# Own-token and branch products in split f32r, the merges of two branches moved among the key and value products, four weight buffers

## The chip, the cores and the metric

The kernel runs as one program on all 8 cores of one Trainium2 chip; every core works on its own 64 prompt tokens and its own sample stream of 16 tokens. The metric is the device time of the slowest core, in microseconds (us). Nothing is exchanged between the cores: each one computes the sums over the earlier tokens that it needs for itself.

## The reference, cut to what matters

One layer of a streaming encoder. The input rows are normalised and modulated (adaLN), multiplied with one wide matrix `w_in`, and its columns feed three recurrent branches:

```python
(z, xbc, dt_raw, gq, gk, gv, gr, glr, mq, mk, mv, mi, mf, mo, br) = jnp.split(h @ p['w_in'], idx, axis=-1)
...
y_a = _group_rmsnorm(y, SSD_GROUPS, p['ssd_norm'])                # SSD, gated by silu(z)
y_b = _group_rmsnorm(o, GLA_HEADS, p['gla_norm']) * silu(gr)      # GLA
y_c = _group_rmsnorm(sigmoid(mo + b_o) * hm, ML_HEADS, p['ml_norm'])  # mLSTM
g = jax.nn.sigmoid(br + p['b_branch']).reshape(bsz, length, 3, D_MODEL)
merged = (g[:, :, 0] * (y_a @ p['w_br_ssd']) + g[:, :, 1] * (y_b @ p['w_br_gla'])
          + g[:, :, 2] * (y_c @ p['w_br_ml']))
return merged @ p['w_out'], ...
```

Then follow a residual, a SwiGLU FFN (`w_ffn_gate`, `w_ffn_up`, `w_ffn_down`) and a second residual. The hidden width is 1024, the FFN's is 2816; all data is float32.

## The kernel before, in words

All weights stream through a ring of `RAW` = 3 buffers (`w_raw`) of 1 MB each: 124 chunks, each 256 columns of a matrix with all 1024 rows, in the order in which the program uses them. A `Load` (line 428) waits on SyncE's queue until its buffer is free.

There are two kinds of product. A plain float32 product reads `w_raw` itself; the profile records each of its matmuls as two. A split product takes the weights as the sum of two f32r tiles: ScalarE copies a half chunk into `w_hi` (line 452), VectorE subtracts it from the original into `w_lo` (line 457), and `three` (line 530, matmuls on lines 534 to 536) adds hi times hi, hi times lo and lo times hi. These two tiles have `SPLIT` = 2 slots. The split of a chunk waits until the product that used the slot last, two split chunks earlier, is done (line 450), and a product on split weights waits for both halves of `w_lo` (line 281). The raw buffer of a split chunk is free once `w_lo` is written; that of a plain one only after its product.

Split before were only the chunks that many tokens need: the convolved SSD columns, the keys and the values (`SPLIT_AT`, line 51). Their products run over 448 earlier tokens in four tiles and over the core's 80 own tokens (`OWN` = 80), five groups of 24 matmuls in `token_unit` (line 541), or in four half units in `conv_units` (line 813). The columns that only the own tokens need are plain: `own_unit` (line 490) for gq and mq, which come out with channels on the partitions, and `rows_unit` (line 503) for z, gr, mo, the twelve gate chunks br and the twelve chunks of the branch matrices. mo and br get their bias by one more product (line 511).

The order of the work is written out by hand. Each step of `plan` puts its instructions on the engines' queues in one pass, so the order of the steps is the order on every engine, and each engine takes its queue strictly from the front. The own-token products are a list of `fillers`, of which `fill(k)` takes k at chosen places (lines 1094 to 1100, 1226, 1233, 1422, 1748, 1786, 1815, 1837, 1930). Loads and splits are woven in at the end (lines 2110 to 2126): at the place of a chunk's load stands the split of the next split chunk, if it is at most two chunks ahead.

The convolution chunks go: four half units on TensorE, their copies on VectorE (lines 834 to 837), the taps for both blocks on VectorE (lines 852 and 855), SiLU on ScalarE (lines 890 to 892), transposes on TensorE (line 918). The normalised rows of a branch (`norm_rows`, line 1374) take squares on ScalarE, a root on GpSimd, a scaling on VectorE, transposes on TensorE (line 525) and a product with the gain on VectorE (line 1409). The merges of all three branches (lines 1964 to 1984) stand together after the last branch, ahead of `w_out` and the FFN (lines 2081 to 2093).

Of the kernel before, what the change touches and what calls it, by code (L numbers as in the profile page):

```python
# [24 lines left out]
P = 128  # L25
# [25 lines left out]
SPLIT_AT = [at for lo, hi in ((C_XBC, C_DT), (C_GK, C_GR), (C_MK, C_MI)) for at in range(lo, hi, CW)]  # L51
# [69 lines left out]
class Core:  # L121


    RAW, SPLIT = 3, 2
# [196 lines left out]
def layer(nc, c, ins, outs):  # L321
# [45 lines left out]
    gate_rows, bias_rows = sb("gate_rows", [P, 56]), sb("bias_rows", [16, CW])  # L367
# [8 lines left out]
    ya, yb, yc = own8("ya"), own8("yb"), own8("yc")  # L376
    z, gr, mo = [sb(name, [OWN, D]) for name in ("z", "gr", "mo")]
    ROOM = KT * OWN + WIDE - OWN

    def blocks(flat, n=KT):  # L380
        return flat[:, 0:n * OWN].rearrange("p (k t) -> p k t", k=n)

    def wide(flat):

        return lambda k: flat[:, k * OWN:k * OWN + WIDE]

    h_flat, mq_flat = [sb(name, [P, ROOM]) for name in ("h_own", "mq")]
    h_own, mq = blocks(h_flat), blocks(mq_flat)
    mk = x_cm
    br = front[0:OWN, 0:3 * D].rearrange("p (i c) -> p i c", i=3)  # L390
# [4 lines left out]
    m_tmp = front[0:OWN, 3 * D:3 * D + 2 * CW].rearrange("p (r c) -> p r c", r=2)  # L395
    hid_rows = front[0:OWN, 3 * D + 2 * CW:3 * D + 2 * CW + 3 * P].rearrange("p (r c) -> p r c", r=3)
    merged, post1, post2 = z, gr, mo
# [15 lines left out]
    def more_loads(sp):  # L413
        sp.dma_start(c.table[:, 2 * P:], ins["table"][:, 2 * P:]).then_inc(S("masks_in"), 16)
        sp.dma_start(vrow[:], ins["vrow"]).then_inc(S("vrow_in"), 16)
        var_u.taken(sp)
        for dst, name in ((w_gate, "w_gate"), (gate_rows[:], "gate_rows"), (bias_rows[:], "bias_rows")):
            sp.dma_start(dst, ins[name]).then_inc(S(name + "_in"), 16)
# [71 lines left out]
    def own_unit(n, engine, take, flat, waits=(), engine_waits=()):  # L490

        unit = Weighted(c, n, None, engine, None, waits, engine_waits)
        acc = unit.bank[:, 0:2 * WIDE].rearrange("p (b t) -> p b t", b=2)
        def products(pe):
            for b in range(2):
                last = product(pe, acc[:, b], lambda k: c.plain_part(n, k, slice(b * P, (b + 1) * P)), wide(flat), KT)
            return last
        unit.products = products
        unit.take = lambda eng: take(eng, acc[:, :, 0:OWN])
        add(unit)  # L500
        return unit

    def rows_unit(n, engine, take, own, waits=(), engine_waits=(), bias=None):

        unit = Weighted(c, n, None, engine, None, waits, engine_waits)
        acc = unit.bank[0:OWN, 0:CW]
        def products(pe):
            if bias is not None:
                pe.wait_ge(S("bias_rows_in"), 16)
                pe.wait_ge(S("table_in"), 16)  # L510
                pe.matmul(acc, ident[0:16, bias:bias + 1].to_broadcast([16, OWN]), bias_rows[:], start=True, stop=False)  # L511
            for k in range(KT):
                last = pe.matmul(acc, own[:, k, :], c.plain_part(n, k, slice(0, CW)), start=(k == 0 and bias is None),  # L513
                                 stop=(k == KT - 1))
            return last
        unit.products = products
        unit.take = lambda eng: take(eng, acc)
        add(unit)
        return unit

# [9 lines left out]
    def three(pe, out, lhs, rhs, steps, before=lambda k: None):  # L530

        for k in range(steps):
            before(k)
            pe.matmul(out, lhs(0, k), rhs(0, k), start=(k == 0), stop=False)  # L534
# [6 lines left out]
    def token_unit(n, lo, hi, engine, take, engine_waits=()):  # L541
# [3 lines left out]
        unit.products = lambda pe: three(pe, acc, lambda i, k: h[:, k, i, lo:hi],  # L545
                                         lambda i, k: c.part(w_parts[i], n, k, slice(0, CW)), KT)
        unit.take = lambda eng: take(eng, acc)
# [22 lines left out]
    def head_pool(pool):  # L570
        pool.memset(c_act[:], 0.0)
        pool.memset(h_flat[:, KT * OWN:ROOM], 0.0)
        pool.memset(power[:], -0.5)
        pool.memset(var[:], 1.0)
        pool.drain().then_inc(S("cleared"), 1)
# [188 lines left out]
    def h_pool(pool):  # L764

        pool.wait_ge(S("h_sample"), 1)
        for q in range(KT // 2):
            pool.wait_ge(S("h_quarter%d" % q), 1)
        pool.tensor_copy(blocks(h_flat), x[:, :, PRE:WIN]).then_inc(S("h_own"), 1)


# [22 lines left out]
    add(Do(pool=h_pool))  # L794
# [274 lines left out]
    def own_projection(dst, c0):  # L1069

        def take(act, acc):
            return act.activation(dst, acc, ACT.Copy)
        return lambda: own_unit(stream("w_in", c0), "act", take, h_flat, (on(c, "h_own"),))

    def rows_projection(dst, c0, func, engine_waits=(), bias=None):

        def take(act, acc):
            return act.activation(dst, acc, func, scale=1.0 if bias is None else 0.5)
        return lambda: rows_unit(stream("w_in", c0), "act", take, h_own, (on(c, "h_own"),), engine_waits, bias)

    ML_US = []
    pairs = lambda t, c0, n: [own_projection(t[:, 2 * i:2 * i + 2, :], c0 + i * CW) for i in range(n // 2)]
    silus = lambda t, c0: [rows_projection(t[:, i * CW:(i + 1) * CW], c0 + i * CW, ACT.Silu) for i in range(D // CW)]
    gates = lambda t, c0, waits, at: [rows_projection(t[:, i * CW:(i + 1) * CW], c0 + i * CW, ACT.Tanh, waits, at + i)
                                      for i in range(D // CW)]
    zs, grs, mos = silus(z, C_Z), silus(gr, C_GR), gates(mo, C_MO, [], 0)
    gqs, mqs = pairs(gq, C_GQ, GLA_H), pairs(mq, C_MQ, KT)

    brs = [u for i in range(3) for u in gates(br[:, i, :], C_BR + i * D, [lambda eng: [u.filled(eng) for u in ML_US[-1]]], 4 + 4 * i)]
    keep = {}  # L1090
    fillers = [(name, u) for name, us in (("z", zs), ("gq", gqs), ("gr", grs), ("mq", mqs), ("mo", mos), ("br", brs))
               for u in us]

    def fill(k):

        for _ in range(k):
            name, u = fillers.pop(0)
            keep.setdefault(name, []).append(u())
# [243 lines left out]
    fill(1)  # L1342
# [31 lines left out]
    def norm_rows(name, y, groups, before, after=lambda: None, between=lambda: None, scale=None, gate=None, dst=None, gain=None, junk=junk_rows):  # L1374
# [34 lines left out]
        return [turned_rows(y, range(4 * i, 4 * i + 4), "dve", lambda dve, acc, i=i: dve.tensor_tensor(  # L1409
# [837 lines left out]
```

## Time and profile before

| | |
|---|---|
| median of 3 runs | 826.29 us (826.12 to 846.29) |
| profiled execution | 822.96 us |
| its span (slowest core, core 3) | 821.4 us |
| spans of all cores | 809.7 to 821.4 us |
| TensorE busy (PE) | 745.5 us, 91% |
| VectorE busy (DVE) | 224.3 us, 27% |
| ScalarE busy (ACT) | 149.1 us, 18% |
| GpSimd busy (POOL) | 51.2 us, 6% |
| read from HBM | 135.20 MB |

All rows are of the slowest core, in microseconds from its first instruction. PE is TensorE, PEld its weight loads, SP SyncE; an arrow such as `bank<-w_hi,acts` gives output and inputs. Matmuls overlap each other, so a matmul's duration is longer than the step from one to the next; steps are taken here from start to start. What stands in brackets is idle time ahead of an instruction and who ended it.

### The profile page before, as it was taken

Reading aid. Unit: us, or ns where it says so; the run is one execution under the profiler, and the core shown is the slowest. Engines: PE = TensorE matmul, PEld = TensorE weight load, DVE = VectorE, ACT = ScalarE, POOL = GpSimd, SP = SyncE. Lnnn points to the kernel's source line nnn. Section 1 sums busy time; section 2 is a strip of 40 time slices with the busy share of each in tenths; the row PEclk is TensorE's granted clock in tenths of the full one; section 3 lists DMA queues with packets and bytes.
Section 4 is the critical chain, followed back from the end, with each engine's and each line's share of the span. In section 5 each row is a group of like instructions: output and inputs, shape, how many; then the busy total and the mean of one; then the engine's idle time right before and its main releaser. Section 6 shows DMA issues by size and latency. Waiting matters only on the chain.

```text
span 821.4 us, 13021 instructions; the slowest of 8 cores (809.7 to 821.4 us)
## 1 busy us (share of the span) xinstructions
PE 745.5 (91%) x4656; PEld 560.3 (68%) x4656; DVE 224.3 (27%) x469; ACT 149.1 (18%) x333; POOL 51.2 (6%) x70
## 2 busy tenths in 40 slices
PE   1659989999999899999999999999999959889895
PEld 0348576989878688999798979765655525445452
DVE  2253654535424433231133121112202131000001
ACT  2031555210311122221211030101000011000001
POOL 0351010001200200000020000000000000000000
PEclk9959779999999899999999999999999978999998
DMA  8961243345822443325206253245455655989893
GB/s 252 316 226 58 103 155 130 130 156 189 278 101 97 154 142 118 121 89 202 103 2 228 97 192 116 103 155 195 163 205 205 235 174 178 257 279 283 247 311 100
DMA packets 21026, 140.61 MB, mean 171 GB/s; under 512 B 2901, under 2 KB 3301, under 8 KB 4582
## 3 DMA queue, kind: packets, MB, share of 16 engines
q1 hardware_dynamic: 20966, 139.78, 50.3%
q8 instruction: 41, 0.67, 0.3%
q14 instruction: 19, 0.16, 0.1%
HBM read 135.20 MB, written 4.57 MB: 170 GB/s over the span
## 4 chain that ended last, share of the span: by engine, by line
PE 80%; DMA 9%; DVE 3%; ACT 2%; issue 2%; POOL 1%; DVEq 1%; POOLq 0%; SPq 0%; ACTq 0%
PE bank L513 14%; PE bank L467 14%; PE bank L534 11%; PE bank L536 11%; PE bank L535 11%; DMA w_raw<-in_weights 9%; PE bank L1956 5%; PE bank L599 3%; PE bank L1923 1%; PE bank L511 1%; PE bank L1824 1%; PE bank L1857 1%; POOL front L721 1%; PE bank L1602 1%; PE bank L1622 1%
## 5 line engine op out<-in xcount | busy, mean ns | idle before, releaser
L534 PE MATMUL bank<-w_hi,acts 128*112 128x256 f32 (+1 forms) x560 | 162.8, 291 | 0.8 <-DVE w_lo L457 0.8
L535 PE MATMUL bank<-w_lo,acts 128*112 128x256 f32 (+1 forms) x560 | 158.0, 282 | 0.0
L536 PE MATMUL bank<-w_hi,acts 128*112 128x256 f32 (+1 forms) x560 | 158.0, 282 | 0.0
L534 PEld LDWEIGHTS bank<-w_hi,acts 128*112 128x112 f32 (+1 forms) x560 | 95.7, 171 | 9.9 <-issue 9.6
L535 PEld LDWEIGHTS bank<-w_lo,acts 128*112 128x112 f32 (+1 forms) x560 | 95.9, 171 | 1.1 <-issue 0.7
L536 PEld LDWEIGHTS bank<-w_hi,acts 128*112 128x112 f32 (+1 forms) x560 | 95.9, 171 | 0.0
L467 PE MATMUL bank<-w_raw,gla_qk 128*80 128x256 f32 x352 | 82.3, 391 | 12.0 <-DMA w_raw<-in_weights 9.1
L513 PE MATMUL bank<-w_raw,h_own 128*80 128x256 f32 x384 | 90.5, 392 | 0.0
L467 PEld LDWEIGHTS bank<-w_raw,gla_qk 128*80 128x80 f32 x352 | 53.0, 155 | 42.3 <-issue 22.2
L513 PEld LDWEIGHTS bank<-w_raw,h_own 128*80 128x80 f32 x384 | 57.8, 154 | 31.9 <-issue 10.2
L457 DVE TENSOR_TENSOR w_lo<-w_raw,w_hi 128x1024 fp32r<-128x1024 f32 (+1 forms) x42 | 48.7, 1199 | 91.0 <-ACT w_hi L452 91.0
L534 PE MATMUL bank<-acts,w_hi 128*128 128x264 f32 (+2 forms) x176 | 54.6, 311 | 12.0 <-DVE acts L753 8.6
L452 ACT ACTIVATE w_hi<-w_raw 128x1024 fp32r<-128x1024 f32 (+1 forms) x42 | 41.0, 1023 | 80.6 <-DMA w_raw<-in_weights 51.9
L535 PE MATMUL bank<-acts,w_hi 128*128 128x264 f32 (+2 forms) x176 | 53.8, 306 | 0.0
L536 PE MATMUL bank<-acts,w_lo 128*128 128x264 f32 (+2 forms) x176 | 53.5, 304 | 0.0
L599 PE MATMUL bank<-w_raw,c_act 128*32 128x256 f32 x384 | 30.4, 440 | 24.9 <-DMA w_raw<-in_weights 24.9
L534 PEld LDWEIGHTS bank<-acts,w_hi 128*128 128x128 f32 (+1 forms) x176 | 35.9, 204 | 14.0 <-issue 13.3
L1956 PE MATMUL bank<-w_raw,front 128*80 128x512 f32 x88 | 39.7, 594 | 2.3 <-DMA w_raw<-in_weights 1.6
L2073 DVE TENSOR_TENSOR front<-front,bank 80x128 f32<-80x128 f32 x22 | 6.2, 284 | 120.8 <-ACT front L2067 120.8
L535 PEld LDWEIGHTS bank<-acts,w_hi 128*128 128x128 f32 (+1 forms) x176 | 36.1, 205 | 0.7
L536 PEld LDWEIGHTS bank<-acts,w_lo 128*128 128x128 f32 (+1 forms) x176 | 36.0, 205 | 0.7
L599 PEld LDWEIGHTS bank<-w_raw,c_act 128*32 128x32 f32 x384 | 11.4, 119 | 36.1 <-issue 31.5
(360 smaller groups left out, 774.7 us busy)
## 6 DMA issues: line engine op xcount, KB each, us to landing
w_raw<-in_weights SPq DMA_DIRECT2D x123, 1024.0 KB, 6.2
front<-in_x SPq DMA_DIRECT2D x2, 1056.0 KB, 9.1
ml_s<-in_s_mlc SPq DMA_DIRECT2D x1, 1024.0 KB, 11.2
out_ssd<-states SPq DMA_DIRECT2D x1, 1024.0 KB, 9.9
out_gla<-gla_s SPq DMA_DIRECT2D x1, 1024.0 KB
out_mlc_p<-states SPq DMA_DIRECT2D x2, 512.0 KB
out_mlc_s<-ml_s SPq DMA_DIRECT2D x2, 512.0 KB
table<-in_table SPq DMA_DIRECT2D x1, 741.0 KB, 8.4
```

The source lines that it names most:

```text
L452: act.activation(c.hi[:, self.no % c.SPLIT, w], c.whole(self.n)[:, w], ACT.Copy).then_inc(c.hi_done, 1)
L457: dve.tensor_tensor(c.lo[:, self.no % c.SPLIT, w], c.whole(self.n)[:, w], c.hi[:, self.no % c.SPLIT, w].bitcast(F32), ALU.subtract).then_i ...
L467: last = pe.matmul(out, lhs(k), rhs(k), start=(k == 0), stop=(k == steps - 1))
L511: pe.matmul(acc, ident[0:16, bias:bias + 1].to_broadcast([16, OWN]), bias_rows[:], start=True, stop=False)
L513: last = pe.matmul(acc, own[:, k, :], c.plain_part(n, k, slice(0, CW)), start=(k == 0 and bias is None), stop=(k == KT - 1))
L534: pe.matmul(out, lhs(0, k), rhs(0, k), start=(k == 0), stop=False)
L535: pe.matmul(out, lhs(0, k), rhs(1, k), start=False, stop=False)
L536: last = pe.matmul(out, lhs(1, k), rhs(0, k), start=False, stop=(k == steps - 1))
L599: last = pe.matmul(c.psum[c.ADA][32 * j:32 * (j + 1), 0:CW], c_act[:, 2 * self.q + k, :], w[:, k, j * CW:(j + 1) * CW], start=(self.q + k ...
L721: last = eng.tensor_scalar(x[:, k, 0:SEQ], x[:, k, 0:SEQ], a1[:, k, 0:1], mod[:, k, 0:1], ALU.mult, ALU.add)
L1602: last = pe.matmul(bank[SEG[s], cols], q_run[:, h, SEG[s]], gla_s[:, s, h, :], start=False, stop=True)
L1956: last = pe.matmul(c.psum[c.HELD[half]][0:OWN, :], self.lhs[:, k, :], w[:, k, half * 512:(half + 1) * 512], start=(self.first and k == 0), ...
```

## The change

Every chunk of `w_in` and of the three branch matrices is now split, 42 chunks more than before; only the adaLN, `w_out` and FFN chunks stay plain. `own_unit` and `rows_unit` are gone. The own tokens' products are `token_unit`s on the split input `h` and give rows; gq and mq go from rows through a `stage` tile and two transposes into their old layout. The bias of mo and br becomes two f32r matmuls on a split copy of the bias rows. The branch outputs are written as a hi and a lo part (`TurnedGain`: four small ScalarE and four small VectorE instructions for each half in place of one VectorE product), and `merge_unit` multiplies them. The gate and the merge of a quarter stand side by side (`gate_and_merge`); the SSD ones are placed after each of the four GLA value chunks, the GLA ones among the mLSTM key and value chunks; the mLSTM merges stay ahead of `w_out`. The weight ring has four buffers. To make room, ya, yb, yc, mo, h_own and two thirds of br are no longer held.

```diff
-SPLIT_AT = [at for lo, hi in ((C_XBC, C_DT), (C_GK, C_GR), (C_MK, C_MI)) for at in range(lo, hi, CW)]
...
-    RAW, SPLIT = 3, 2
+    RAW, SPLIT = 4, 2
...
-        if what[0] == "small" or what[0] == "w_in" and what[1] in SPLIT_AT:
+        if what[0] in ("small", "w_in", "w_br_ssd", "w_br_gla", "w_br_ml"):
...
+        def act(self, act):
+            ...
+            for i, b in enumerate(self.blks):
+                last = act.activation(y_own[:, b, 0, :], self.acc[:, i, :], ACT.Copy, scale=self.gain[:, b:b + 1])
+            last.then_inc(S("y_hi"), 1)
+        def dve(self, dve):
+            dve.wait_ge(S("y_hi"), self.no)
+            for i, b in enumerate(self.blks):
+                last = dve.scalar_tensor_tensor(y_own[:, b, 1, :], self.acc[:, i, :], self.gain[:, b:b + 1],
+                                                y_own[:, b, 0, :].bitcast(F32), ALU.mult, ALU.subtract)
...
+        def products(pe):
+            if gate is not None:
+                pe.wait_ge(S("bias"), 1)
+                one = pick[:, gate:gate + 1].to_broadcast([16, hi - lo])
+                pe.matmul(acc, one, bias[:, 0, :], start=True, stop=False)
+                pe.matmul(acc, one, bias[:, 1, :], start=False, stop=False)
+            return three(pe, acc, lambda i, k: h[:, k, i, lo:hi], lambda i, k: c.part(w_parts[i], n, k, slice(0, CW)), KT,
+                         first=gate is None)
+    def merge_unit(n, take, waits=(), engine_waits=()):
+        unit.products = lambda pe: three(pe, acc, lambda i, k: y_own[:, k, i, :],
...
-    ya_us = norm_rows("ya", z, 2, on(c, "ya_gated"), lambda: fill(1), ada, dst=ya, gain="ssd_norm")
+    ya_us = norm_rows("ya", z, 2, on(c, "ya_gated"), ada, ada, gain="ssd_norm")
...
+    fill(2, ssd_merges)
...
+    fill(1, br_mls)
+    fill(1, mos)
+    fill(2, gla_merges)
...
-    yc_us = norm_rows("yc", ..., lambda: fill(1), lambda: fill(1), ...)
+    yc_us = norm_rows("yc", ..., lambda: steps(3), lambda: steps(2), ...)
-    while fillers:
-        fill(1)
-        steps(2)
```

In the diff `act` and `dve` belong to `TurnedGain` and `products` to `token_unit`. `ssd_merges` is filled after each of the four GLA value chunks; `br_mls` after the first mLSTM state, after mk chunks 1 and 3 and among the mLSTM outputs; `mos` four times among these; `gla_merges` after the second mLSTM state, after mk chunk 2 and among the mLSTM value chunks.

The first place is ScalarE's queue around the third convolution chunk of the SSD inputs (chunk 20, `w_in` column 1536). `mid` holds the convolution's sums; the four products behind it are gr's. Before:

```order
L890 ACTIVATE mid<-mid 128x448 [waits conv_sum]
L891 ACTIVATE x_cm<-mid 128x64
L892 ACTIVATE x_cm<-mid 128x16
L1078 ACTIVATE gr<-bank 80x256 [waits unit_full]
L951 ACTIVATE states<-bank 128x256 [waits unit_full]
L452 ACTIVATE w_hi<-w_raw 128x1024 [waits weights_in0,unit_full]
L452 ACTIVATE w_hi<-w_raw 128x1024
L1078 ACTIVATE gr<-bank 80x256 [waits unit_full] x2
```

In the changed kernel:

```order
L908 ACTIVATE mid<-mid 128x448 [waits conv_sum]
L909 ACTIVATE x_cm<-mid 128x64
L910 ACTIVATE x_cm<-mid 128x16
L445 ACTIVATE w_hi<-w_raw 128x1024 [waits weights_in2,unit_full]
L445 ACTIVATE w_hi<-w_raw 128x1024
L1114 ACTIVATE gr<-bank 80x256 [waits unit_full]
L969 ACTIVATE states<-bank 128x256 [waits unit_full]
L445 ACTIVATE w_hi<-w_raw 128x1024 [waits weights_in3,unit_full]
L445 ACTIVATE w_hi<-w_raw 128x1024
```

The split of gr's next chunk (buffer 2) is new and stands behind the SiLU of the convolution, which waits for VectorE's taps; before, the only split there was that of the next convolution chunk.

The second place is ScalarE's queue ahead of the first convolution chunk of the SSD inputs (chunk 13). Lines 1106 and 1109 before, 1173 and 1176 in the changed kernel, are the exponentials and logarithms of GLA's gates. Before:

```order
L1063 ACTIVATE late<-late 128x2x16
L452 ACTIVATE w_hi<-w_raw 128x1024 [waits weights_in1,unit_full]
L452 ACTIVATE w_hi<-w_raw 128x1024
L1078 ACTIVATE z<-bank 80x256 [waits unit_full]
L1106 ACTIVATE front<-front 112x512 [waits bank_free1,bank_free2,bank_free3,bank_free4,bank_free5]
L1106 ACTIVATE front<-front 112x512 x3
```

In the changed kernel:

```order
L1081 ACTIVATE late<-late 128x2x16
L445 ACTIVATE w_hi<-w_raw 128x1024 [waits weights_in0,unit_full]
L445 ACTIVATE w_hi<-w_raw 128x1024
L1114 ACTIVATE z<-bank 80x256 [waits unit_full]
L1173 ACTIVATE front<-front 112x512 [waits bank_free1,bank_free2,bank_free3,bank_free4,bank_free5]
L1173 ACTIVATE front<-front 112x512 x3
L1173 ACTIVATE rs<-rs 80x512
L1176 ACTIVATE front<-front 112x512 x4
L1176 ACTIVATE rs<-rs 80x512
L445 ACTIVATE w_hi<-w_raw 128x1024 [waits weights_in1,unit_full]
L445 ACTIVATE w_hi<-w_raw 128x1024
```

Where the convolution chunk's split stood (buffer 1) there is now that of z's second chunk (buffer 0), and the convolution chunk's split has moved behind all the exponentials and logarithms.

The third place is ScalarE's queue after the first GLA value chunk: `gvo` is the last piece taken of that chunk, `gla_s` a state, `stage` a gate. Before:

```order
L1337 ACTIVATE gvo<-bank 80x256 [waits unit_full]
L1488 ACTIVATE mid<-bank 128x320 [waits unit_full,ssd_over]
L1510 ACTIVATE late<-bank 128x480 [waits unit_full,la]
L1472 ACTIVATE gla_s<-bank 128x256 [waits unit_full]
L452 ACTIVATE w_hi<-w_raw 128x1024 [waits weights_in2,unit_full]
L452 ACTIVATE w_hi<-w_raw 128x1024
```

In the changed kernel:

```order
L1404 ACTIVATE gvo<-bank 80x256 [waits unit_full]
L445 ACTIVATE w_hi<-w_raw 128x1024 [waits weights_in2,unit_full]
L445 ACTIVATE w_hi<-w_raw 128x1024
L1145 ACTIVATE stage<-bank 80x256 [waits unit_full]
L445 ACTIVATE w_hi<-w_raw 128x1024 [waits weights_in3,unit_full]
L445 ACTIVATE w_hi<-w_raw 128x1024
L1555 ACTIVATE mid<-bank 128x320 [waits unit_full,ssd_over]
L1577 ACTIVATE late<-bank 128x480 [waits unit_full,la]
L1539 ACTIVATE gla_s<-bank 128x256 [waits unit_full]
```

Two splits stand now between the value chunk and the work on GLA's scores: the merge's (buffer 2), which needs the slot that the value chunk used and has the gate's product alone to be made in, and the next value chunk's.

## Rows read from the trace of the kernel before

**Rows 1.** The page, parts 1 and 2: busy time, and the granted clock in 40 slices.
```profile
PE 745.5 (91%) x4656; PEld 560.3 (68%) x4656; DVE 224.3 (27%) x469; ACT 149.1 (18%) x333; POOL 51.2 (6%) x70
...
PEclk9959779999999899999999999999999978999998
```

**Rows 2.** Windows: length, then busy time of PE, PEld, DVE, ACT, POOL, clock, DMA share, GB/s.
```profile
123.00:224.00 101.00, 100.43 (x709) 86.42 (x708) 46.90 (x101) 28.04 (x62) 12.05 (x22) 1.00 0.51 174
```

**Rows 3.** The chain that ended last: start, length, what.
```profile
473.53 0.58 PE bank L511 x2
474.12 3.61 PE bank L513 x16
...
576.25 3.41 PE bank L1870 x29
...
593.93 10.52 PE bank L513 x48
```

**Rows 4.** Timeline of TensorE, own-token tile of a value chunk: start, duration.
```profile
334.45 0.28 PE L534 MATMUL bank<-w_hi,acts 128*80 128x256 f32 x1
...
336.46 0.28 PE L536 MATMUL bank<-w_hi,acts 128*80 128x256 f32 x1
```

**Rows 5.** Timeline of TensorE, two plain mq chunks.
```profile
206.11 7.28 PE L467 MATMUL bank<-h_own,w_raw 128*128 128x96 f32 x64
```

**Rows 6.** Timelines of TensorE, VectorE and ScalarE behind the third SSD convolution chunk.
```profile
174.71 3.62 PE L513 MATMUL bank<-w_raw,h_own 128*80 128x256 f32 x16
178.16 1.89 PE L467 MATMUL bank<-front,mid 112*128 112x256 f32 x8
...
186.80 1.04 PE L918 MATMUL bank<-table,mid 128*112 128x128 f32 x8
...
179.22 2.47 DVE L855 SCALAR_TENSOR_TENSOR mid<-mid,vec 128x531 f32<-128x531 f32 x3
...
182.41 0.20 ACT L892 ACTIVATE x_cm<-mid 128x16 f32<-128x16 f32 x1
```

**Rows 7.** Timelines of ScalarE and TensorE: one chunk from split to product.
```profile
220.34 2.00 ACT L452 ACTIVATE w_hi<-w_raw 128x1024 fp32r<-128x1024 f32 x2 [5.32 <-DMA w_raw<-in_weights]
...
224.21 0.34 PE L534 MATMUL bank<-w_hi,acts 128*112 128x256 f32 x1 [0.78 <-DVE w_lo L457]
```

**Rows 8.** Timelines ahead of and in the first SSD convolution chunk.
```profile
88.03 8.87 PE L513 MATMUL bank<-w_raw,h_own 128*80 128x256 f32 x32
...
103.47 0.56 PE L534 MATMUL bank<-acts,w_hi 128*128 128x264 f32 x1 [1.62 <-DVE w_lo L457]
...
110.70 0.36 PE L534 MATMUL bank<-acts,w_hi 128*128 128x264 f32 x1 [1.75 <-ACT z L1078]
...
99.59 2.00 ACT L452 ACTIVATE w_hi<-w_raw 128x1024 fp32r<-128x1024 f32 x2 [0.21 <-issue]
...
108.05 0.61 ACT L1109 ACTIVATE rs<-rs 80x512 f32<-80x512 f32 x1
...
112.24 0.42 DVE L1116 TENSOR_SCALAR la_own<-la_own 80x512 f32<-80x512 f32 x1
```

**Rows 9.** Groups by shape: transposes of z's rows, with idle time ahead of them.
```profile
L525 PE MATMUL bank<-table,z 80*128 80x80 f32 x24 | 3.8, 306 | 11.2 <-DVE z L2039 8.2 <-DVE z L1403 3.0
```

**Rows 10.** Timelines: an adaLN chunk; last mLSTM head taken, gain columns after it.
```profile
308.15 1.07 PE L599 MATMUL bank<-w_raw,c_act 128*32 128x256 f32 x16
...
563.00 0.48 DVE L1829 TENSOR_SCALAR mid<-bank,late 80x256 f32<-80x256 f32 x1 [5.63 <-PE bank L1824]
...
572.67 0.35 DVE L1910 SCALAR_TENSOR_TENSOR sums<-mod,vec 128x16 f32<-128x16 f32 x3
```

**Rows 11.** Timeline of TensorE in the FFN, a product behind a wait.
```profile
712.23 5.34 PE L467 MATMUL bank<-w_raw,gla_qk 128*80 128x256 f32 x16 [2.35 <-DMA w_raw<-in_weights]
```

**Rows 12.** Waits in the FFN: us in total, times, longest.
```profile
PE bank L467 <- DMA w_raw<-in_weights: 9.1, 6, 2.3
```

**Rows 13.** Windows: the middle of the FFN, columns as in rows 2.
```profile
738.00:787.00 49.00, 43.52 (x168) 24.22 (x168) 2.27 (x8) 3.18 (x16) 0.00 (x0) 1.00 0.90 276
```

More of the change, by code:

```diff
@@ L488, in joined @@
         return dve.tensor_reduce(dst, acc.rearrange("p b s t -> p b t s"), AX, ALU.add)
[L490 to L519, printed above, removed]
     def turned_rows(rows, blks, engine, take, waits=(), engine_waits=()):
@@ L1081, in layer @@
-    ML_US = []
[L1082 to L1086, printed above, removed]
@@ new lines, in stage_slot, with turned_projection, go, turn_it @@
+    def stage_slot():
+        no = len(stage_users)
+        free = (stage_users[no - 2],) if no >= 2 else ()
+        return stage[:, no % 2 * CW:(no % 2 + 1) * CW], free
+    def turned_projection(name, dst, c0):
+        def go():
+            rows, free = stage_slot()
+            got = token_unit(stream("w_in", c0), PRE, WIN, "act", lambda act, acc: act.activation(rows, acc, ACT.Copy), free)
+            def turn_it():
+                made = turned_rows(rows, range(2), "dve", lambda dve, acc: dve.tensor_copy(dst, acc), (got.taken,))
+                keep.setdefault(name, []).append(made)
+                turned.append(made)
+            turned = []
+            turns_due.append(turn_it)
+            stage_users.append(lambda eng: turned[0].filled(eng))
+        return go
@@ L1100, in layer, with fill @@
+    keep = {}
+    fillers = zs + gqs + grs + mqs
+    ssd_merges = [f for q in range(4) for f in gate_and_merge(0, q)]
+    gla_merges = [f for q in range(4) for f in gate_and_merge(1, q)]
+    def fill(k, queue=None):
+        queue = fillers if queue is None else queue
+        for _ in range(k):
+            due = turns_due[:]
+            del turns_due[:]
+            queue.pop(0)()
+            for turn_it in due:
+                turn_it()
     fill(1)
@@ L1372, in layer, with norm_rows @@
     junk_rows, junk_low = mid[0:OWN, 1984:1984 + D], mid[0:OWN, 960:960 + D]
-    def norm_rows(name, y, groups, before, after=lambda: None, between=lambda: None, scale=None, gate=None, dst=None, gain=None, junk=junk_rows):
+    def norm_rows(name, y, groups, before, after=lambda: None, between=lambda: None, scale=None, gate=None, free=(), gain=None, junk=junk_rows):
         per = D // groups
@@ L1899, in ml_store @@
         return Do(sp=go)
[L1901 to L1902 removed]
+    yc_us = norm_rows("yc", yc_rows, 4, lambda eng: [on(c, "yc_gated")(eng)] + [u.taken(eng) for u in yb_us], lambda: steps(3), lambda: steps(2),
+                      scale=den, free=(lambda eng: merge_us[7].filled(eng),), gain="ml_norm", junk=junk_low)
     ada_turn(5)
```

191 lines of the change are left out of this document (114 added, 77 removed).

## The prediction

> **What bounds the kernel now.** I read the page first: TensorE is busy 91% of the span, the next engine 27%, and the granted clock is almost everywhere the upper level of 2.4 GHz [rows 1]. Then windows by stage: from 123 to 224 us TensorE works 100.43 of 101.00 us [rows 2]. There the order on TensorE alone sets the time: a shorter product is a gain, and a wait that TensorE did not have is a loss of its whole length. Only in the FFN does it wait for weights: 9.1 us in six waits [rows 12], with the DMA engines at a share of 0.90 [rows 13]. Last I read the timelines around each new split, since an engine takes its queue from the front and the place of a split is part of the change.
>
> The sum is made against the profiled execution, 822.96 us; the median of the runs is 3.3 above it. About 2%, 16.5 us, is what a measurement of this kernel can tell from no change.
>
> **(a) Products on TensorE: -33.1.** A plain rows product of a chunk takes 10.52 / 3 = 3.5 us from start to start, 0.58 + 3.61 = 4.19 with its bias [rows 3]; a gq or mq chunk 7.28 / 2 = 3.6 [rows 5]. A split own-token product has 24 matmuls at (336.46 - 334.45) / 17 = 0.118 us [rows 4], so 2.83, and 3.07 with two bias matmuls. Twenty chunks without bias, less the first two z that (c) prices, are 18 x 0.67 = 12.1. Sixteen with bias are 16 x 1.12 = 17.9. Six gq and mq, with 0.25 for their turns, are 6 x 0.52 = 3.1. The steps are measured ones; bounds -29 to -34.
>
> **(b) Splits behind the SSD convolutions: +27.1.** From the start of a split on ScalarE to its first product are 224.21 - 220.34 = 3.87 us [rows 7]. In the third convolution zone, the own product behind the chunk starts at 174.71, but SiLU is through only at 182.41 + 0.20 = 182.61, after the taps at 179.22 [rows 6]. The next own chunk's split now stands behind that SiLU, so its product can start at 186.48. TensorE has until then one split product and the state's 1.89: 174.71 + 2.83 + 1.89 = 179.43. It idles 7.05. Before, three plain products filled this time. The second zone is alike. The first has the gates' prefix products in front, I take 4.5; the fourth has one more short product in a row, 8.5. Together 27.1. A rows product cannot pass the split, and a split cannot pass SiLU: bounds 20 to 30.
>
> **(c) The start: +4.5.** Before, z0 and z1 ran as one 8.87 us piece from 88.03, and ScalarE split the first SSD convolution chunk at 99.59 [rows 8]. Now z1's split has that place; z1 runs at about 103.5. The convolution chunk's split comes after the logarithms (108.05 + 0.61), and its `w_lo` after VectorE's part of them (112.24 + 0.42) [rows 8]: first product near 112.66 + 2.7 = 115.4. Four half units at 2.9 end at 127.1, against 122.6 now, where three of the four ran from 110.70. Bounds 2 to 7.
>
> **(d) Short products in a row: +22.5.** With two slots a split may start when the product two chunks earlier is done, so it has one product as its cover: 3.87 + 0.2 for the semaphore against 2.83 to 3.07, a wait of 1.0 where two short products follow each other. In the GLA and mLSTM stretch I count, from the order and these durations, five such waits at 1.0 (5.0); three SSD merges at 1.4, two splits at 1.9 and one at 2.4 with a state copy ahead of them on ScalarE (10.4); mk2 and mv2 at 1.6 and 0.6, and five of 0.25 (3.45); the last two mLSTM merges at 1.85 (3.7). Where a big product of five groups stands between, nothing is lost. Bounds: 0, if something I take for short covers it, and 30.
>
> **(e) Norms: +6.8.** The root of ya was covered by one filler of about 3.6, now by an adaLN chunk of 1.07 [rows 10]: the wait of 3.0 [rows 9] grows by 2.6. At yc, VectorE takes the last head at 563.00 and reaches the gain columns at 572.67, ready at 573.6 [rows 10]: a chain of 10.6. The hi and lo parts of yc and the mLSTM steps taken in between put about 2 on it, and TensorE has as cover the steps' 3.41 [rows 3], and some 5 more: 10.6 + 2 - 8.4 = 4.2. Bounds 0 to 10.
>
> **(f) The clock: +6.8.** After 2.35 us idle, a product in the FFN took 5.34 in place of the usual 3.61 [rows 11, 3]: 1.7 lost, with the grant at the half level. The four idles of (b) are longer; 4 x 1.7. The short ones of (d) I put at nothing. Bounds 0, and 17 if the waits of (d) do it too.
>
> The Trainium skill ("TensorE: Matmul & The Clock Gate", section "HAM oscillation — how this bites in real kernels") says that bursts of matmuls with waits between them put the array back to half rate at each wait. The trace agrees at that one place [rows 11]. By this rule the waits of (d) would cost their share of clock too; that is rival 3.
>
> **(g) Four buffers: -8.** FFN: of the 9.1 waited [rows 12] and the 1.7 lost to the clock I give back 6, since 276 GB/s at a share of 0.90 is 307 at full share, and a fourth buffer lends one chunk, 1 MB, about 3.4 us at that rate, twice over the stretch. TensorE being later ahead of the FFN leaves the buffers full. At the head, 2 for an earlier load. Bounds 0 and -13, all of the 10.8 and the head's.
>
> The Trainium skill ("HBM Reference", section "Specifications (TRN2)") gives each core some 358 GB/s when both of a pair stream. This trace stays under it, at 307 [rows 13]; by the page's figure all of the FFN's waits would go and the term would be -13.
>
> **(h)** More takes of the mLSTM steps on VectorE before the mixing root: +1, bounds 0 to 3. TensorE's other new work, transposes for gq and mq, is in (a); ScalarE's 42 splits at 2.0 us [rows 7] are 84 us more on an engine with 149 busy, which is no bound by itself: 233 of 820.
>
> **Sum:** -33.1 + 27.1 + 4.5 + 22.5 + 6.8 + 6.8 - 8 + 1 = +28. 823 + 28 = 851 for a profiled execution, 854 for the median.
>
> **Rivals.**
> 1. *The splits are covered, the products count (faster).* ScalarE and VectorE are idle most of the time [rows 1], and the convolution's chain might give way. Then -33.1 - 8 and nothing else: 826.3 - 41.1 = 785, up to 805 with a part of the waits. Against it: rows 6 and the order of ScalarE's queue in the first place shown. Chance 0.10.
> 2. *Only the long waits come (no change).* (b), (c) and (f) as forecast, but (d) covered (e) half so, and the FFN's waits all gone: -33.1 + 27.1 + 4.5 + 6.8 + 3.4 - 13 = -4, about 822; 815 to 841 with parts of (d) and (e). For it: one chunk's load and copies end at places I could only place to half a microsecond, and (d) is many small terms of one kind. Chance 0.22.
> 3. *The clock falls in the short waits too (slower still).* The ten or so waits of 1.4 to 2.4 cost a further 1.0 on average, and the load side gives nothing since the DMAs are near their share [rows 13]: 854 + 10 + 8 = 872. It decides as soon as waits of 1.5 us bring the half level. Chance 0.12.
> The forecast itself turns on (b) and (d): from 22 us of waits on, what (a) and (g) bring beyond (c), (e), (f) and (h) is used up.
>
> **How the numbers follow.** Forecast 0.56, at 854, its own range 842 to 866. Rivals 0.10, 0.22, 0.12. Faster by over 2% (below 809.8): 0.10. Slower (above 842.8): the forecast but for 0.03 of it, and rival 3: 0.65. Within 2%: 0.25. The range of 8 in 10 leaves out rival 1 and half of rival 3: 820 to 870.
>
> **What would show it.** Right: on TensorE four idles of 4 to 8 us ahead of a `w_hi` own product, ended by VectorE's `w_lo`, in the four convolution zones; the third convolution chunk's successor 18.5 us after it in place of 13.2; the first convolution chunk's products near 115; per GLA value chunk two or three waits for `w_lo` of 1 to 2.4; the FFN's waits for DMA at 3 to 5; TensorE's busy time near 715. Wrong: own products that follow one another without idle time through the zones (then rival 1), a stretch of values and merges with less than 8 us of waits for `w_lo` (rival 2), or products of 24 matmuls at much over 0.118 each after short waits (rival 3).

## The result, and the profile after

The changed kernel took 872.75 us in the median (871.61 to 873.3, 4 runs). Beside the kernel before on the same chip its ratio was 1.056 (95% interval 1.054 to 1.059): clearly slower. The forecast was 854 with a range of 820 to 870. On two later chips the same kernel took 859.1 and 857.6 us, ratios 1.041 (1.039 to 1.043) and 1.038 (1.031 to 1.045). The difference between 873 and 859 goes with a stretch of low clock on some of the cores, which is told below.

The page of the changed kernel, parts 1 and 2, as in [rows 1]:

```profile
PE 752.3 (86%) x4908; PEld 599.1 (69%) x4908; DVE 329.0 (38%) x578; ACT 236.9 (27%) x443; POOL 53.7 (6%) x68
...
PEclk9778688898778878899999999999987696999998
```

TensorE does not get less busy (745.5 before, 752.3 now), though 42 products got shorter: the clock row says why, it is below 9 over most of the first half of the span. And 871.5 - 752.3 = 119 us are idle, against 821.4 - 745.5 = 76. The waits of TensorE, in total, times and longest:

```profile
PE bank L533 <- DVE w_lo L450: 48.6, 19, 11.5
...
PE bank L487 <- DVE z L2100: 5.5, 1, 5.5
PE bank L460 <- DMA w_raw<-in_weights: 3.4, 2, 1.8
PE bank L2001 <- DVEq L1989: 3.2, 1, 3.2
PE bank L507 <- DVE z L1472: 2.8, 1, 2.8
PE bank L614 <- DVE turned_mod L623: 2.6, 1, 2.6
PE bank L548 <- DVE w_lo L450: 2.6, 3, 1.1
```

51.2 us in 22 waits are for `w_lo`, the second half of a split. Before there were 2.4 in two. The waits for weights in the FFN fell from 9.1 [rows 12] to 3.4. Where the long ones are, in the timeline of TensorE (idle time ahead in brackets):

```profile
100.90 0.47 PE L533 MATMUL bank<-w_hi,acts 128*80 128x256 f32 x1 [11.47 <-DVE w_lo L450]
...
142.18 0.47 PE L533 MATMUL bank<-w_hi,acts 128*80 128x256 f32 x1 [4.46 <-DVE w_lo L450]
...
171.44 0.47 PE L533 MATMUL bank<-w_hi,acts 128*80 128x256 f32 x1 [6.95 <-DVE w_lo L450]
...
204.53 0.47 PE L533 MATMUL bank<-w_hi,acts 128*80 128x256 f32 x1 [6.95 <-DVE w_lo L450]
...
240.27 0.47 PE L533 MATMUL bank<-w_hi,acts 128*80 128x256 f32 x1 [7.06 <-DVE w_lo L450]
...
399.75 0.32 PE L533 MATMUL bank<-w_hi,y_parts 128*80 128x256 f32 x1 [1.14 <-DVE w_lo L450]
```

The first is z's second chunk, the next four are the second own-token product of each convolution zone, the last is one of the short ones ahead of a merge. The third zone again, on ScalarE; it answers to [rows 6]:

```profile
199.93 0.58 ACT L908 ACTIVATE mid<-mid 128x448 f32<-128x448 f32 x1 [2.18 <-DVE mid L873]
200.41 0.24 ACT L909 ACTIVATE x_cm<-mid 128x64 f32<-128x64 f32 x1
200.56 0.20 ACT L910 ACTIVATE x_cm<-mid 128x16 f32<-128x16 f32 x1
200.67 1.99 ACT L445 ACTIVATE w_hi<-w_raw 128x1024 fp32r<-128x1024 f32 x2
```

The split starts the moment SiLU is through, and its product starts at 204.53, 3.86 us later, as [rows 7] gave. And behind this idle time the products themselves are slow:

```profile
206.93 0.42 PE L535 MATMUL bank<-w_hi,acts 128*80 128x256 f32 x1
207.14 0.42 PE L533 MATMUL bank<-w_hi,acts 128*80 128x256 f32 x1
...
208.22 0.28 PE L533 MATMUL bank<-w_hi,acts 128*80 128x256 f32 x1
208.34 0.28 PE L534 MATMUL bank<-w_lo,acts 128*80 128x256 f32 x1
```

From one start to the next are 0.21 us up to 207.8 and 0.12 after that: the granted clock at 1.2 GHz, then at 2.4.

Last, two cores of this one run, windows 260 to 300 us, core 0 and core 2 (columns as in [rows 2]):

```profile
260.00:300.00 40.00, 36.15 (x315) 30.52 (x313) 16.94 (x24) 4.13 (x9) 5.32 (x3) 0.99 0.26 90
```

```profile
260.00:300.00 40.00, 40.00 (x297) 34.92 (x296) 13.14 (x22) 6.53 (x13) 0.00 (x0) 0.81 0.22 78
```

Core 2 is busy all the time and gets through less, at a grant of 0.81, a level between the two. It ended at 871.5 us and core 0, without this stretch, at 852.3.

### The profile page after: what moved, and what is told of

The parts are those of the page before. It is cut to its first block, busy times and chain, and to the rows that moved or that the text cites. A ratio compares the mean times of both kernels' runs of the same rounds, so it can differ in the third digit from the quotient of the medians.

```text
span 871.5 us, 13929 instructions; the slowest of 8 cores (850.0 to 871.5 us)
## 1 busy us (share of the span) xinstructions
PE 752.3 (86%) x4908; PEld 599.1 (69%) x4908; DVE 329.0 (38%) x578; ACT 236.9 (27%) x443; POOL 53.7 (6%) x68
## 4 chain that ended last, share of the span: by engine, by line
PE 72%; DVE 9%; DMA 6%; issue 5%; ACT 4%; DVEq 1%; POOL 1%; SPq 0%; ACTq 0%; POOLq 0%
PE bank L533 15%; PE bank L535 13%; PE bank L534 13%; PE bank L460 12%; DMA w_raw<-in_weights 6%; PE bank L2031 5%; DVE w_lo L450 5%; ACT w_hi L445 2%; PE bank L614 2%; DVE mid L873 2%; PE bank L2001 2%; PE bank L1935 1%; PE bank L1902 1%; POOL front L736 1%; DVEq L872 1%
## 5 line engine op out<-in xcount | busy, mean ns | idle before, releaser
L533 PE MATMUL bank<-w_hi,acts 128*112 128x256 f32 (+1 forms) x800 | 242.2, 303 | 43.4 <-DVE w_lo L450 41.2
L534 PE MATMUL bank<-w_lo,acts 128*112 128x256 f32 (+1 forms) x800 | 235.7, 295 | 0.0
L535 PE MATMUL bank<-w_hi,acts 128*112 128x256 f32 (+1 forms) x800 | 235.3, 294 | 0.0
L450 DVE TENSOR_TENSOR w_lo<-w_raw,w_hi 128x1024 fp32r<-128x1024 f32 (+1 forms) x126 | 150.5, 1235 | 126.9 <-ACT w_hi L445 126.5
L533 PEld LDWEIGHTS bank<-w_hi,acts 128*112 128x112 f32 (+1 forms) x800 | 140.8, 176 | 62.1 <-issue 62.0
L445 ACT ACTIVATE w_hi<-w_raw 128x1024 fp32r<-128x1024 f32 (+1 forms) x126 | 124.9, 1040 | 86.3 <-PE bank L535 55.2
L534 PEld LDWEIGHTS bank<-w_lo,acts 128*112 128x112 f32 (+1 forms) x800 | 141.4, 177 | 1.1 <-issue 1.0
L535 PEld LDWEIGHTS bank<-w_hi,acts 128*112 128x112 f32 (+1 forms) x800 | 140.9, 176 | 0.0
L533 PE MATMUL bank<-acts,w_hi 128*128 128x264 f32 (+2 forms) x176 | 53.6, 304 | 9.4 <-DVE acts L768 8.9
L534 PE MATMUL bank<-acts,w_hi 128*128 128x264 f32 (+2 forms) x176 | 52.8, 300 | 0.0
L1402 ACT ACTIVATE front<-bank 112x256 f32<-112x256 f32 x32 | 12.3, 385 | 86.7 <-PE bank L535 86.7
L533 PE MATMUL bank<-w_hi,y_parts 128*80 128x256 f32 x96 | 28.1, 293 | 7.8 <-DVE w_lo L450 7.1
```

The costliest lines, as they stand in the source:

```text
L445: act.activation(c.hi[:, self.no % c.SPLIT, w], c.whole(self.n)[:, w], ACT.Copy).then_inc(c.hi_done, 1)
L450: dve.tensor_tensor(c.lo[:, self.no % c.SPLIT, w], c.whole(self.n)[:, w], c.hi[:, self.no % c.SPLIT, w].bitcast(F32), ALU.subtract).then_i ...
L533: pe.matmul(out, lhs(0, k), rhs(0, k), start=(k == 0 and first), stop=False)
L534: pe.matmul(out, lhs(0, k), rhs(1, k), start=False, stop=False)
L535: last = pe.matmul(out, lhs(1, k), rhs(0, k), start=False, stop=(k == steps - 1))
L1402: us = tiles(lambda j: token_unit(n, j * TJ, (j + 1) * TJ, "act", lambda act, acc: act.activation(ring[:, j, :], acc, ACT.Copy), free), be ...
```

## The experiments

The runs came in four sets, each on one chip with its own runs of the kernel before: e1 to e4, e5 to e8, e9 to e12, e13 to e16. Ratios are to before on the same chip.

**e1: the second own-token split ahead of the second block's taps.** In the four convolution zones the `Do` of taps and SiLU is cut in two and the next split goes between.

```diff
-        add(Do(pool=go_pool, dve=go_dve, act=go_act))
+        add(Do(pool=go_pool, dve=lambda dve: go_dve(dve, (0,))))
+        add(Early())
+        add(Do(dve=lambda dve: go_dve(dve, (1,)), act=go_act))
```

> The changed kernel with one thing moved: in the four convolution zones the split of the second own-token chunk stands between the convolution's taps of its two blocks, no longer behind SiLU. Theory A (the long idles of TensorE in these zones cost their own length, and it is after them that the granted clock falls, in the zones and for a long stretch behind them): the four idles of 25.4 us shrink to about 1.5 each, so -20, and the clock comes back with them, -30 or more: 872 - 50 = 815 to 825. Theory B (the clock falls for another reason, more f32r products and more work on ScalarE and VectorE): only the idle time goes, 872 - 20 = 850, and the stretch 240 to 400 us still shows 0.8 on most cores.

Measured 856.5 us, 1.036 (1.034 to 1.039). Beside the 859 that the changed kernel takes on a chip without the low stretch, this is 2.6 us, not 20, and even that is not shown, since the two stand on different chips and the intervals of their ratios touch (1.034 to 1.039 here, 1.039 to 1.043 in e9). The edit did what it says, and the idle time moved on. TensorE in the third zone:

```profile
199.63 0.32 PE L536 MATMUL bank<-w_hi,acts 128*80 128x256 f32 x1 [1.88 <-DVE w_lo L450]
...
207.51 0.47 PE L536 MATMUL bank<-w_hi,acts 128*80 128x256 f32 x1 [3.32 <-DVE w_lo L450]
```

The second product waits 1.9 in place of 7, and now the third waits 3.3, since its split stands behind the SiLU that this edit made later. On VectorE the row of work is unbroken: taps, `w_lo`, taps.

```profile
196.92 2.35 DVE L450 TENSOR_TENSOR w_lo<-w_raw,w_hi 128x1024 fp32r<-128x1024 f32 x2
199.19 0.55 DVE L873 TENSOR_SCALAR mid<-mid,vec 128x531 f32<-128x531 f32 x1
199.82 2.46 DVE L876 SCALAR_TENSOR_TENSOR mid<-mid,vec 128x531 f32<-128x531 f32 x3
```

I read this as one chain too many for the zone's length with two slots, and not one split in a bad place; a third slot was not tried. (The expectation set theory A against B by 872; with the low stretch absent here the two can't be told by this run's time.)

**e2: as e1, and the splits of z's second chunk and of the first SSD convolution chunk earlier.**

```diff
     la_us = [la_unit(j) for j in range(NJ + 1)]
+    add(Early())
...
     fill(1)
+    add(Early())
     def la_act(act):
```

> As e1_early_split, and at the start the split of z's second chunk stands ahead of the convolution of the C columns, and that of the first SSD convolution chunk ahead of GLA's exponentials. The one idle of 11.5 us ahead of z's second chunk should shrink to about 8, the waits for the first convolution chunk go: 5 to 8 us less than e1_early_split. If the start is held by VectorE's and ScalarE's own chain to the decays, it is the same as e1 within 2 us.

Measured 852.4, 1.031 (1.028 to 1.034), 4.1 less than e1. The start's splits are worth about what (c) said.

**e3 and e11: the kernel before with four idles.**

```diff
+    def stall(no):
+        def act(act):
+            for i in range(7):
+                act.drain()
+                last = act.activation(junk[:], junk[:], ACT.Copy)
+            last.then_inc(S("stall"), 1)
+        add(Do(act=act, pe=lambda pe: pe.wait_ge(S("stall"), no + 1)))
```

> The kernel before, with four waits put on TensorE where the changed kernel has its long idles in the SSD convolution zones: ScalarE copies a scratch tile seven times behind its SiLU, and TensorE waits for it. No product is changed. The idle time itself should be 4 x 5 to 8 us = 20 to 30. Theory A: the clock falls too, on most cores for over a hundred microseconds, so 826 + 25 + 30 = about 880. Theory B: 826 + 25 + 7 = about 858, and the granted clock returns to full behind each idle.

> The kernel before with four idles of 7 to 9 us again. It had no such stretch in e3_before_with_idles. If long idles bring the stretch wherever a chip is prone to it, this run has it when e9_after_third has: over 880. If it needs the changed kernel's own load as well: 868, clock 0.93.

Measured 869.6, 1.052 (1.048 to 1.055), and 868.8, 1.053 (1.050 to 1.056). Of e3, TensorE:

```profile
141.73 6.47 PE L513 MATMUL bank<-w_raw,h_own 128*80 128x256 f32 x16 [6.75 <-ACT junk L1231]
...
249.09 1.14 PE L467 MATMUL bank<-h_own,w_raw 128*128 128x96 f32 x4 [9.35 <-ACT junk L1231]
```

The four idles add up to 6.75 + 7.88 + 8.07 + 9.35 = 32 us, and the time rose by 42: 10 us are clock and what follows from it, 2.6 per idle, where I had put 1.7. A product that takes 3.6 at full clock took 6.47. No long stretch at a low grant came with them, in either run; but no trace of the changed kernel and its variants in these two sets has it either (e1, e2, e4, e9, e10), so this does not test what brings it.

**e8: the same with one scratch copy.**

> The kernel before with the four waits of e3_before_with_idles, but one scratch copy each, so about 3 to 5 us shorter each: 10 to 18 us idle in all. It prices a shorter wait. If a wait of 3 us and more brings the half level, as 2.35 did in the FFN, each costs its length and 2 to 4 us of clock: 826 + 14 + 12 = 852; if only the long ones do: 840.

Measured 1.034 (1.025 to 1.042) of before, with idles of 2.88, 4.02, 4.21 and 5.34, together 16.5 us, so about 11 more than the idles themselves (an interval of 7 either way). Behind 2.88 the product was whole, behind 4.02 it was slow:

```profile
136.70 3.65 PE L513 MATMUL bank<-w_raw,h_own 128*80 128x256 f32 x16 [2.88 <-ACT junk L1231]
162.47 5.41 PE L467 MATMUL bank<-h_own,w_raw 128*128 128x96 f32 x32 [4.02 <-ACT junk L1231]
```

**e4 and e10: the changed kernel with three weight buffers** (`RAW, SPLIT = 3, 2`).

> The changed kernel with three weight buffers. It undoes what the fourth buffer gives: my term of 8 us says about 880, with TensorE waiting some 9 us for weights in the FFN again in place of 3.4. If the fourth buffer gives nothing that lasts: 873.

> The changed kernel with three weight buffers again, now beside the changed kernel. It had no such stretch of low clock in e4_after_three_buffers. If the stretch comes with the set of runs, both show it here or neither; if it comes with the fourth buffer, only e9_after_third does. In time, three buffers: 5 to 8 us more of waits in the FFN.

Measured 877.2, 1.061 (1.057 to 1.065), and 877.8, 1.062 (1.058 to 1.066). Beside e9's 859.1 the fourth buffer is worth 18.7 us, over twice my 8. The FFN has little of it: its waits are 6.7 us in e10 and 3.3 in e9. One piece stands in the middle, where a split waits for its chunk; ScalarE of e10, and the product behind it:

```profile
522.46 2.00 ACT L445 ACTIVATE w_hi<-w_raw 128x1024 fp32r<-128x1024 f32 x2 [5.16 <-DMA w_raw<-in_weights]
```

```profile
526.34 0.53 PE L533 MATMUL bank<-w_hi,acts 128*112 128x256 f32 x1 [5.80 <-DVE w_lo L450]
```

With three buffers a late load reaches TensorE through the split. The larger part is clock: TensorE's busy time is 743.3 in e10 and 734.2 in e9.

**e5, e9 and e16: the changed kernel again.**

> The changed kernel as it is, once more, beside the others of this set. The stretch from 220 to 375 us at a granted clock of 0.81 was there in the first profile and not in that of e4_after_three_buffers. If it belongs to the kernel, this run shows it again and takes 872; if it belonged to the conditions of that set of runs, the clock is about 0.92 on all cores and the time 860 to 867.

> The changed kernel again, as the measure for the others of this set. Both its profiles so far show a granted clock of about 0.76 to 0.81 on cores 2 to 7 for 100 to 170 us from the convolution zones on, and a fast run 1.056 times before. Expected: the same again, if that belongs to the kernel.

> The changed kernel as it is. 859 with a granted clock of 0.92 on all cores, as in e9_after_third, if this set is free of the low stretch; 868 to 873 with about 0.89 on cores 2 to 7 if not.

e5: 1.056 (1.045 to 1.067), its best run 867.8, with 0.81 in the same window on core 2 and 0.97 on core 0. e9: 859.1, e16: 857.6, with a mean clock of 0.916 to 0.924 on every core in the profiled runs. Core 2 of e9, windows as above:

```profile
260.00:300.00 40.00, 36.45 (x314) 30.57 (x312) 16.93 (x24) 4.04 (x9) 5.40 (x3) 0.98 0.28 93
```

So the stretch is not in every set: the run on record and e5 had it, e9 and e16 did not. But on e5's chip it is not this kernel's alone. In the profiled run of e6 the cores 6 and 7 have it, and core 4 does not; windows of core 7, then of core 4:

```profile
160.00:240.00 80.00, 80.00 (x440) 63.06 (x439) 34.00 (x68) 17.25 (x41) 12.07 (x15) 0.81 0.53 180
```

```profile
160.00:240.00 80.00, 79.36 (x553) 65.87 (x552) 37.66 (x77) 16.74 (x38) 11.90 (x14) 1.00 0.59 201
```

Core 7 ended at 838.8 us and core 4 at 818.9. In e7's profiled run four cores have it at the same place. The kernel before was not traced on that chip, but in ten of its thirteen runs there two or four cores had a mean grant of 0.86 to 0.93 beside 0.95 to 0.96 on the others, and took 831 to 873 us beside some 817. So the stretch goes with the chip or the moment, and kernels without the zones' long idles have it; the changed kernel had it on more cores, six or eight in each of the four runs on record. What sets it off, no run shows.

**e6: own-token products of z, gq, gr and mq plain, all else as changed.**

```diff
-        if what[0] in ("small", "w_in", "w_br_ssd", "w_br_gla", "w_br_ml"):
+        if what[0] in ("small", "w_br_ssd", "w_br_gla", "w_br_ml") or what[0] == "w_in" and not any(
+                lo <= what[1] < hi for lo, hi in ((C_Z, C_XBC), (C_GQ, C_GK), (C_GR, C_GLR), (C_MQ, C_MK))):
```

> The changed kernel, with the own-token products of z, gq, gr and mq plain again as in the kernel before (18 chunks: 8 of z and gr, 2 of gq, 4 of mq), so that no split stands behind the convolution's SiLU. Gates, mo and merges stay split, the merges stay where the change put them, four buffers. Theory A (the zones and the start hold most of the loss): their idles go, 25 + 6, with their clock, 15 to 20, and 14 products get 0.6 longer, +8: e5_after_again less 40, about 822. Theory B (the waits of the merges and norms are as large as those of the zones): less 20 only, 845.

Its ratio, from the runs in which no core had the stretch, is 0.997 (0.992 to 1.002): level with before. From e9's 1.041 it is some 36 us; the 48 from e5's 1.056 count the stretch as well. The expectation gave 40 for theory A and 20 for B: the zones and the start hold nearly all of the loss.

**e7: as e6, with the state product between gate and merge in three of the SSD merges.**

> As e6_own_plain, and for three of the four SSD merges the GLA state product stands between the gate and the merge, so that a second product covers the merge's split. The waits of 1.0 ahead of the merge and of 1 to 1.4 ahead of the next should shrink: 3 to 5 us less than e6_own_plain; if the state copy on ScalarE then delays the next split, 0.

In each of its five runs two or four cores had the low stretch, so no ratio was formed; the median, 841.5, is that of e6 beside it (841.9), where most runs had it too. In its trace the waits ahead of three merges are gone and one of 1.44 stands ahead of each next chunk: 1.00 + 0.39 became 0 + 1.44. The wait moved; no gain is shown.

**e12: as e6, with the four own-token chunks directly behind a convolution chunk split.**

> As e6_own_plain, but of the own-token chunks the one directly behind each convolution chunk (z's third, gq's first, gr's second, mq's first) is split: its split falls into the convolution's products and stands ahead of the taps and of SiLU, so it costs TensorE no wait. Four products 0.6 us shorter: 2 to 3 us less than e6_own_plain, about 0.994 of before. If the split of the next convolution chunk comes late by it: 1 to 3 us more.

Measured 825.0, 0.9986 (0.9969 to 1.0003). The zones' long idles are absent, which shows that a split placed within the convolution's products brings no such idle; the 2 to 3 us it should give can't be told from e6.

**e13: the structure of the changed kernel, every own-token and branch product plain.** The rule for splits keeps only what was split before, `merge_unit` and `token_unit` read `w_raw`, and `TurnedGain` gives way to one VectorE product.

> The structure of the changed kernel (gates and merges in their new places, four buffers, gq and mq by turned rows), but all its own-token and branch products plain again. If the split products are what costs, and the fourth buffer gives what e10_three_buffers_again lost without it, this is faster than before: the FFN's waits of 10 us go, 826 - 10 = about 815. If the moves cost as much by themselves, it is 826 or more.

Measured 819.0, 0.991 (0.988 to 0.994). Moves and fourth buffer alone are a gain of 7 us, though the moves bring a loss of clock of their own (under (f) below). All of the loss, 39 us from here to e16, is the split products.

**e14: the changed kernel with plain merges.**

```diff
-        unit.products = lambda pe: three(pe, acc, lambda i, k: y_own[:, k, i, :], ...)
+        unit.products = lambda pe: product(pe, acc, lambda k: y_own[:, k, :],
+                                           lambda k: c.plain_part(n, k, slice(0, CW)), KT)
```

> The changed kernel with the twelve merge products plain (the own-token products stay split, and the convolution zones as they are). The short waits of 1.0 to 1.9 ahead of merges and of the chunks behind them go, some 13 us, with part of their clock; twelve products get 0.65 longer, +8: 5 to 12 us less than e16_after_fourth. If the short waits cost no clock and others take their place: equal.

Measured 848.6, 1.028 (1.022 to 1.033), 9.0 less than e16. Twelve products are about 0.6 us longer, and the kernel is faster: the short waits fell from 52.2 + 2.6 = 54.8 us (e9) to

```profile
PE bank L496 <- DVE w_lo L449: 40.2, 9, 11.6
...
PE bank L511 <- DVE w_lo L449: 2.6, 3, 1.1
```

which is 42.8, and 12 less idle time against 7 more product would be 5; 2 of the rest are in the norms, whose hi and lo parts are gone too (the wait for VectorE at yc, 3.2 in e9, is 1.2), and where the last 2 are is not shown.

**e15: own-token and merge products plain, as e12 otherwise;** split are gates, mo and four own-token chunks.

> As e12_first_own_split, with the merges plain too: split are only gates, mo and four own-token chunks, of which each has a longer product as cover. It keeps 1.1 x 16 + 0.65 x 4 = 20 us of shorter products and the fourth buffer, and has almost no waits for splits: e12_first_own_split (0.9986 of before) less 13 to 20 us of waits and clock, plus 8: about 815 of 826, faster than both kernels. If the gates' splits still wait: 822.

Measured 815.7, 0.987 (0.982 to 0.992). This is the fastest version, faster than both kernels; against e13 (0.991) the intervals overlap, so what the remaining splits add is not shown. Its waits for `w_lo` are 6.5 us in all.

## Why the forecast was right in kind and short in size

**Direction and bound.** TensorE's order sets the time where I said, and the change made the kernel slower.

**(a)** Forecast -33.1. Undisturbed split products take 2.83 us from start to start, the plain ones in the FFN 3.45 rather than 3.5. Over 42 chunks that is 2 us less of a gain. The step holds: -31.

**(b)** Forecast idles 4.5, 7.05, 7.05, 8.5, together 27.1. Measured 4.46, 6.95, 6.95, 7.06: 25.4 (26.3 in e9). The step holds, for the reason given.

**(c)** Forecast +4.5. z's second product stands at 100.90 where I put 103.5; the first convolution chunk then goes through without the two waits of [rows 8], and the row that follows it (`m_diag`, 122.67 before) comes at 127.48: +4.8 (+6.4 in e9). It holds, and e2 shows that a better order gives back about that.

**(d)** Forecast 22.5. In e9 the waits for `w_lo` are 54.8, less 26.3 in the zones and 11.6 at the start: 17 us, each of 0.5 to 1.9. Too high by 5, as I counted waits behind state copies at up to 2.4, and the largest is 1.9.

**(e), (h)** ya's wait of 3.0 became 2.8 and one of 2.6 ahead of the adaLN chunk that is now its cover (lines 1472 and 623): +2.4. yc's is 3.2 where I had 4.2. The wait of the mixing root fell from 8.2 + 2.0 to 5.5, where I had +1. Together +1 in place of +8.

**(f) is the step that failed.** I priced the clock at 6.8: four long idles at 1.7, all else at nothing. Busy time at less than the full grant, as a sum over 4 us windows of busy time x (1 - grant), is 24.1 us in the profile of before, 41.7 in e9 (46.5 in e16) and 70.1 on core 2 of the run on record. So it is +18 on a chip without the stretch; TensorE's busy time is 734.2 in e9, where I had put 715. With the stretch the sum is +46, not all of which is time: 28 more by the sum were 14 more on the clock. By place, for e9:

- The four zones: 8.2 where before had 0, so 2.1 for each long idle (2.6 in e3), as more than one product runs at the half level behind it. Here my price was nearly right.
- About yc's norm, from 640 to 676 us: 10.3 where before had 1.7 at that place (560 to 592). Own-token products stood there before as cover, and only the small mLSTM step products stand now. I had put nothing. It comes with the moves and not with the splits: e13, all plain, has 9.6 there. Windows of e9, then of e13:

```profile
640.00:676.00 36.00, 32.76 (x148) 19.41 (x147) 13.78 (x42) 7.19 (x21) 1.00 (x1) 0.67 0.09 30
```

```profile
608.00:640.00 32.00, 30.67 (x127) 17.18 (x125) 9.19 (x32) 3.26 (x10) 1.00 (x1) 0.68 0.08 31
```

- The short waits: from 316 to 616 us, with waits of up to 1.4, nothing is lost, as I had put it. But behind the longest one, 1.86 ahead of an mLSTM merge, the steps go to 0.21 us, and a product in the FFN behind 1.90 took 5.34; from 616 to 640 us 3.1 are lost where before had nothing. Lines of e9:

```profile
400.00:600.00 200.00, 192.00 (x1532) 171.79 (x1534) 77.11 (x114) 63.50 (x111) 4.78 (x4) 1.00 0.47 160
```

```profile
622.08 0.32 PE L533 MATMUL bank<-w_hi,y_parts 128*80 128x256 f32 x1 [1.86 <-DVE w_lo L450]
...
781.60 5.34 PE L460 MATMUL bank<-w_raw,gla_qk 128*80 128x256 f32 x16 [1.90 <-DMA w_raw<-in_weights]
```

The length of a wait alone does not decide: in e16 the same kind of product behind 2.07 took 3.65:

```profile
781.67 3.65 PE L460 MATMUL bank<-w_raw,gla_qk 128*80 128x256 f32 x16 [2.07 <-DMA w_raw<-in_weights]
```

**(g)** Forecast -8, 6 of it in the FFN. Its waits for weights fell from 9.1 to 3.3, so -6. The 18.7 between e9 and e10 are another quantity: what the changed kernel would lose without the fourth buffer. I had looked for the buffer's worth only in the FFN and at the head; it also seems to cover the splits, each of which needs its chunk 4 us earlier than a plain product does. One such wait stands in e10's trace, and no run changes the buffers alone in a kernel without the new splits.

**Sum.** On a chip without the stretch the kernel is 33 us slower (1.041); the forecast was 28. The measured terms, -31 + 26 + 5 + 17 + 1 + 18 - 6, give 30. Errors of (d), (e) and (h) one way, 12 us, and of (f) the other, 11 us, nearly cancel; that the sum came so near is luck in this part. The other 13.6 us, from 859.1 to 872.75, are the stretch of 0.81, which the forecast did not have and whose cause stays open. The range, up to 870, had no room for a clock effect of that size.

**The rivals.** Rival 1 (splits covered, 785) is out: 51 us of waits. Rival 2 (short waits covered) is out too, by 17 us of them. Rival 3 gave nearly the time on record (872), and mostly not for its reason: of the short waits only the longest brought the half level, and the FFN's waits fell by 6 us, not by nothing. The Trainium skill's rule that waits between bursts put the array back to half rate ("TensorE: Matmul & The Clock Gate", section "HAM oscillation — how this bites in real kernels") holds here behind every long idle (0.21 against 0.12 us a step). The waits in the case that the section describes are of 3 to 5 us; I had applied it to waits of 1.0 to 2.4. Here it does not show behind waits of up to 1.4, nor behind the 2.88 of e8, and it shows behind some of about 1.9 and not behind others. The skill's 358 GB/s for each core ("HBM Reference", section "Specifications (TRN2)") would, by my estimate, have taken all FFN waits away; with four buffers the trace of the run on record comes to 282 GB/s at a share of 0.91, which I estimate at 310 at full share, and 3.4 us of waits stay:

```profile
740.00:850.00 110.00, 105.20 (x417) 61.36 (x416) 5.67 (x20) 9.11 (x40) 0.00 (x0) 0.98 0.91 282
```

## What to carry to other kernels

A cheaper product is a gain only while its preparation is covered: here 0.6 us saved on TensorE asked for 3.9 us of split on two other engines, and with two slots a short product covers only 2.8 of that. Put such preparation where a long product runs (e12), and leave short products in a row plain (e14, e15). Price an idle of the bounding engine above its length, 2.1 to 2.6 us more here for idles of 4 to 9 us. When products are moved away, ask what the engine is left with at the old place: here that cost some 9 us of clock. And look for what a buffer is worth at every consumer of it and not just where the DMA waits show.

## What the runs showed of the hardware that was not expected

In the run on record, and in e5, core 2 was granted a mean clock of 0.71 to 0.87 in every 20 us from 200 to 380, the zones' idles included, while core 0 had 0.97 to 0.99 in the window from 260 to 300; the same program in e9 and e16 had no such stretch on any core. With TensorE never idle in the window from 260 to 300 us, the grant stayed at 0.81, so it was not waiting for work to return. In e6, with no long idle in the zones, cores 6 and 7 stayed at 0.81 from 160 to 240 us, again with TensorE never idle, while core 4 beside them had 1.00 at the same work; it cost them 16 to 20 us. Not all eight cores at full work bring it: in e9 the grant was 1.00 on every core from 320 to 600 us. Two programs are thus best compared on one chip, core by core, before a difference of 2% is laid to the program.
